# One-hots of a gate scatter: one two-step operation per token, and the second one-hots on VectorE alone

## What was changed

The first one-hots are written per token: compare iota with the token's `i1`, then multiply with its gate, in one `tensor_scalar` whose two scalars are columns of PSUM, with iota read from a copy in PSUM. The second one-hots of all eight tokens are written by VectorE, in two comparisons of four tokens each; GpSimd's and ScalarE's parts are gone, and O2 has one buffer of eight.

```diff
-        O2a = nc.alloc_sbuf_tensor_at("O2a", [P, 4, NK], F16, offset=base_hot + 8 * NK * 4)
-        O2b = nc.alloc_sbuf_tensor_at("O2b", [P, 2, 4, NK], F16, offset=base_hot + 12 * NK * 4)
+        O2 = nc.alloc_sbuf_tensor_at("O2", [P, 8, NK], F16, offset=base_hot + 8 * NK * 4)
...
+        iota_p = ps[:, 3, T:T + NK]
...
-            def hot_second(e):
-
-                o = O2b[:, e % 2, :, :].rearrange("p k n -> p (k n)")
-                act.wait_ge(dist_ready, e + 1)
-                act.activation(o, o, ACT.Square).then_inc(dist2_ready, 1)
-                act.wait_ge(dist2_ready, e + 1)
-                act.activation(o, o, ACT.Relu, bias=ones[:, 0:1], scale=-1.0).then_inc(hot2_ready[1], 1)
...
-            dve.wait_ge(lt_ready, 1)
+            dve.tensor_copy(iota_p, iota).then_inc(gate_packed, 1)
+            dve.wait_ge(gate_packed, 2)
...
-                dve.tensor_tensor(O1[:, 4 * half:4 * half + 4, :], iota4, of_four(i1_l, e, half),
-                                  ALU.is_equal).then_inc(eq_ready, 1)
-
-            def hot_gated(e, half):
-
-                o = O1[:, 4 * half:4 * half + 4, :]
-                dve.wait_ge(eq_ready, 2 * e + half + 1)
-                if e == 0:
-                    dve.wait_ge(gate_packed, 1)
-                dve.tensor_tensor(o, o, of_four(gate_l, e, half), ALU.mult).then_inc(hot_ready, 1)
+                for n in range(4 * half, 4 * half + 4):
+                    t = 8 * e + n
+                    hot = dve.tensor_scalar(O1[:, n, :], iota_p, i1_l[:, t:t + 1], gate_l[:, t:t + 1],
+                                            ALU.is_equal, ALU.mult)
+                hot.then_inc(hot_ready, 1)
+
+            def hot_second(e, half):
+
+                dve.tensor_tensor(O2[:, 4 * half:4 * half + 4, :], iota4, of_four(i2_l, e, half),
+                                  ALU.is_equal).then_inc(hot2_ready[half], 1)
 
             for e in range(ROUNDS):
                 hot_first(e, 0)
-                dve.tensor_tensor(O2a[:, :, :], iota4, of_four(i2_l, e, 0), ALU.is_equal).then_inc(hot2_ready[0], 1)
-                hot_gated(e, 0)
+                hot_second(e, 0)
                 hot_first(e, 1)
+                hot_second(e, 1)
                 if e >= 2:
                     product_round(e - 2)
-                hot_gated(e, 1)
                 if e >= 1:
                     gated_round(e - 1)
...
-            def distance(e):
-                if e >= 2:
-                    pool.wait_ge(gate_mm, 2 * e - 2)
-                pool.tensor_tensor(O2b[:, e % 2, :, :], iota4, of_four(tmp[2], e, 1), ALU.subtract).then_inc(dist_ready, 1)
```

More of the change, by code:

```diff
@@ L163, in two_block_kernel @@
         O1 = nc.alloc_sbuf_tensor_at("O1", [P, 8, NK], F32, offset=base_hot)
-        O2a = nc.alloc_sbuf_tensor_at("O2a", [P, 4, NK], F16, offset=base_hot + 8 * NK * 4)
-        gate_w = nc.alloc_sbuf_tensor_at("gate_w", [P, T], F32, offset=base_hot + 10 * NK * 4)
-        O2b = nc.alloc_sbuf_tensor_at("O2b", [P, 2, 4, NK], F16, offset=base_hot + 12 * NK * 4)
+        O2 = nc.alloc_sbuf_tensor_at("O2", [P, 8, NK], F16, offset=base_hot + 8 * NK * 4)
+        gate_w = nc.alloc_sbuf_tensor_at("gate_w", [P, T], F32, offset=base_hot + 12 * NK * 4)
         gate_h = gate_w[:, :].bitcast(F16).rearrange("p (t x) -> p t x", x=2)
@@ L317, in two_block_kernel @@
         tr_mm, spill_done = sem("tr_mm"), sem("spill_done")
-        lists_ready, lt_mm, lt_ready, exp_in, exp_ready = (
-            sem("lists_ready"), sem("lt_mm"), sem("lt_ready"), sem("exp_in"), sem("exp_ready"))
+        lists_ready, lt_mm, exp_in, exp_ready = sem("lists_ready"), sem("lt_mm"), sem("exp_in"), sem("exp_ready")
         hot2_ready = [sem(f"hot2_ready{i}") for i in range(2)]
-        gm_ready, prod_ready, eq_ready = sem("gm_ready"), sem("prod_ready"), sem("eq_ready")
-        dist_ready, dist2_ready = sem("dist_ready"), sem("dist2_ready")
+        gm_ready, prod_ready = sem("gm_ready"), sem("prod_ready")
         hot_ready, gate_mm, gate_out = sem("hot_ready"), sem("gate_mm"), sem("gate_out")
@@ L899, in _ @@
             act.activation(gate_h[:, :, 1], gate_l, ACT.Copy, scale=GATE_SCALE).then_inc(gate_high, 1)
-            act.activation(tmp[2][:, :], i2_l, ACT.Copy).then_inc(lt_ready, 1)
             early_step(TOP - 2)
@@ L927, in gelu_round @@
                 ins.then_inc(gelu_ready, 1)
-            hot_second(0)
             early_gelu(TOP - 1)
@@ L932, in _ @@
                 hi(C_U + TOP + 3 + e)
-                if e + 1 < ROUNDS:
-                    hot_second(e + 1)
                 gates_out(e)
@@ L1923, in _ @@
                 pool_low(C_U + TOP - 1 + n)
-            pool.wait_ge(lt_ready, 1)
-            def distance(e):
-                if e >= 2:
-                    pool.wait_ge(gate_mm, 2 * e - 2)
-                pool.tensor_tensor(O2b[:, e % 2, :, :], iota4, of_four(tmp[2], e, 1), ALU.subtract).then_inc(dist_ready, 1)
-            distance(0)
             pool_low(C_U + TOP + 2)
-            distance(1)
             for e in range(ROUNDS):
                 pool_low(C_U + TOP + 3 + e)
-                if e + 2 < ROUNDS:
-                    distance(e + 2)
             pool.wait_ge(fin_in, 48)
@@ L2496, in _ @@
                         mm = pe.matmul(ps[:, gate_bank(e) + half, k * P:(k + 1) * P], O1[:, n, :].bitcast(F16).rearrange("p (i x) -> p i x", x=2)[:, :, part],
-                                       (O2a, O2b[:, e % 2])[half][:, k, :], start=(part == 1), stop=(part == 0))
+                                       O2[:, n, :], start=(part == 1), stop=(part == 0))
                     if k == 3:
```

## What the kernel has to compute

```python
ids = jnp.take_along_axis(cand_id, best_j, axis=-1)     # cand_id = i1 * 128 + i2
gates = jax.nn.softmax(best_v, axis=-1)
...
ub = jnp.take(u_tab, ib, axis=0)
a = jnp.einsum('td,ted->te', xb, ub, preferred_element_type=jnp.float32)
w = gb * jax.nn.gelu(a, approximate=False)
vb = jnp.take(v_tab, ib, axis=0)
return jnp.einsum('te,ted->td', w.astype(vb.dtype), vb)
```

## Where the time went without the edit

| what | value |
|---|---|
| median of 3 runs | 1291.79 us |
| the profiled execution's span | 1288.8 us |
| PE, DVE, ACT, POOL busy over the span | 97%, 76%, 59%, 30% |
| first and last gate product (line 2496) start at | 588.3 us, 717.4 us |
| DVE, PE, ACT, POOL busy in 652 to 668 us | 16.00, 16.00, 15.87, 13.81 us |
| first chunk product of a round starts, first gate product of the next starts | 708.85, 711.80 us |
| DVE TENSOR_TENSOR of 128x512 from PSUM (line 1655), 128x256 (line 1694) | 0.685, 0.417 us |
| DVE TENSOR_SCALAR of 128x256 in SBUF, no pointer (line 1052), one pointer (line 1221) | 0.294, 0.352 us |
| granted TensorE clock, all 40 slices | 9 or more tenths |

### One profiled run, no edit

One profiled execution on the slowest core, in us unless ns is written; L12 is line 12 of the kernel. 1 busy time (PEld: TensorE's weight loads), 2 busy tenths in 40 slices (PEclk: granted clock), 3 DMA queues, 4 the chain that ended last, 5 costly groups with the idle time before them and its releaser, 6 DMA issues.

```text
span 1288.8 us, 26239 instructions
## 1 busy us (share of the span) xinstructions
PE 1253.4 (97%) x8596; PEld 1136.5 (88%) x8596; DVE 980.7 (76%) x1851; ACT 756.8 (59%) x1293; POOL 385.8 (30%) x254
## 2 busy tenths in 40 slices
PE   7999999999999989999999999999999999999997
PEld 7999999898999979999999888888888888888885
DVE  6999988997987767997999765656666666666666
ACT  6434454565766655558999645455555555555554
POOL 1189812225160147788888200000000000000000
PEclk9999999999999999999999999999999999999999
DMA  9978876453776245554443565556665556655662
GB/s 374 336 243 258 263 252 224 162 169 111 246 236 210 92 157 177 168 182 146 129 139 122 163 192 184 193 182 227 210 192 184 184 189 195 183 185 185 195 187 74
DMA packets 69344, 248.15 MB, mean 193 GB/s; under 512 B 7968, under 2 KB 8352, under 8 KB 68512
## 3 DMA queue, kind: packets, MB, share of 16 engines
q1 hardware_dynamic: 59920, 213.04, 51.1%
q10 hardware_dynamic: 9360, 34.27, 7.9%
HBM read 244.66 MB, written 2.62 MB: 192 GB/s over the span
## 4 chain that ended last, share of the span: by engine, by line
PE 60%; DVE 8%; ACT 6%; issue 3%; POOL 2%; DMA 0%; DVEq 0%; POOLq 0%; ACTq 0%
PE ps L2525 27%; PE ps L1952 11%; PE ps L2536 10%; PE ps L2538 5%; DVE O L1655 2%; ACT WH L506 2%; DVE O L1646 2%; PE ps L2123 1%; DVE A L1632 1%; ACT A L917 1%; DVE WL L1035 1%; ACT O2b L911 1%; POOL tmp L1891 1%; PE ps L2142 1%; ACT O2b L909 1%
## 5 line engine op out<-in xcount | busy, mean ns | idle before, releaser
L1035 DVE TENSOR_TENSOR WL<-raw,WH 128x1024 fp32r<-128x1024 f32 x320 | 407.1, 1278 | 84.4 <-ACT WH L506 81.1
L506 ACT ACTIVATE WH<-raw 128x1024 fp32r<-128x1024 f32 x392 | 409.8, 1052 | 51.8 <-PE ps L2538 19.6
L1952 PE MATMUL ps<-X,WH 128*128 128x256 f32 x1888 | 349.6, 286 | 2.0 <-DVE WL L1035 1.8
L1952 PEld LDWEIGHTS ps<-X,WH 128*128 128x128 f32 x1888 | 293.4, 192 | 3.1 <-DVE WL L1035 2.4
L1952 PE MATMUL ps<-X,WL 128*128 128x256 f32 x944 | 266.9, 283 | 0.0
L2536 PE MATMUL ps<-X,WH 128*128 128x512 f32 x576 | 205.6, 397 | 0.0
L2525 PE MATMUL ps<-WH,wvL 128*128 128x512 f32 x496 | 195.5, 394 | 0.0
L2525 PE MATMUL ps<-WL,wvH 128*128 128x512 f32 x496 | 195.3, 394 | 0.0
L2525 PE MATMUL ps<-WH,wvH 128*128 128x512 f32 x496 | 195.3, 394 | 0.0
L1918 POOL TENSOR_TENSOR WL<-raw,WH 128x1024 fp32r<-128x1024 f32 x72 | 173.5, 2412 | 59.0 <-ACT WH L506 58.9
L1952 PEld LDWEIGHTS ps<-X,WL 128*128 128x128 f32 x944 | 180.5, 191 | 0.0
(11 more groups left out here) (358 smaller groups left out, 2280.3 us busy)
## 6 DMA issues: line engine op xcount, KB each, us to landing
raw<-stream SPq DMA_DIRECT2D x392, 512.0 KB, 4.2
ada<-adaT ACTq DMA_DIRECT2D x47, 512.0 KB, 4.3
bias<-att_bias ACTq DMA_DIRECT2D x8, 512.0 KB, 4.9
x<-xT ACTq DMA_DIRECT2D x2, 512.0 KB, 5.7
raw<-stream SPq DMA_DIRECT2D x4, 256.0 KB, 5.9
ws<-wsT SPq DMA_DIRECT2D x1, 1024.0 KB, 8.4
lng<-rows SPq DMA_DIRECT2D x1, 1024.0 KB, 7.6
lnb<-rows SPq DMA_DIRECT2D x1, 1024.0 KB, 8.6
```

What stands on the lines that cost most here:

```text
L506: act.activation(WH[:, slot, :], raw[:, slot, :], ACT.Copy).then_inc(h_done, 1)
L1035: dve.tensor_tensor(WL[:, slot, :], raw[:, slot, :], WH[:, slot, :].bitcast(F32), ALU.subtract).then_inc(l_done, 1)
L1952: mm = pe.matmul(out_ap, a(kc), b(kc), start=(first and kc == 0 and i == 0), stop=(last and kc == KC - 1 and i == 2))
```

## Forecast, written ahead of the run

VectorE was taken to set the pace in the 32 rounds, TensorE close behind. Growth of 0.8 us a round, about 0.4 in the first, made some 22 us; less a little for a faster mode, 1312 us, range 1297 to 1321.

## On the chip

The edit cost 1.5% of the run time.

The changed kernel took 1309.7 us (median of 4 runs, 1308.25 to 1311.06) against 1291.3 us before (4 runs): ratio 1.0147, 95% interval 1.0133 to 1.0162, slower by 18.4 us.

What follows compares the result with a forecast made beforehand.

Steps and rivals of the forecast that it cites:

- The price of a small operation: VectorE's 128-element one-hot instructions: 0.13 for elements, 0.06 fixed, 0.12 for two pointers, 0.31 to 0.33 us each.
- the durations of two instructions on a single element: One tiny instruction with two pointers took 0.29 us and one with none 0.17, so a pointer costs 0.06 us.
- one spacing of 0.39 us: A pair with one pointer each took 0.86 us where one takes 0.47, so the pointer cost isn't hidden.
- the break-even of 0.225: VectorE's round: price in us of a small instruction at which eight equal the saved 3.00 - 1.20 us.
- The strongest way to the other side: Pointer reads overlap the previous instruction: small ones 0.20 us apart, round 0.2 us shorter, 1285 us; chance of faster 0.14.
- the forecast's 3.8 us for TensorE's own work: TensorE's work per round, 3.8 us, can't cover VectorE's growth, so all of that is on the path.
- The sum over the rounds: VectorE's round grows by 0.8 us, about 0.4 in the first rounds; some 22 us over 32 rounds.
- The allowance for a faster mode: A little taken off the sum, as 352 ns for a one-pointer instruction on SBUF hints at a faster mode.

## Looking back

### Why the prediction was right

The forecast was 1312 us in a range of 1297 to 1321; 1309.7 us was measured.

**The main cause.** In the 32 gate rounds VectorE was already the engine that set the pace (in the first dozen together with ScalarE), with its instructions back to back, and the change lengthens its queue. A late round was 4.27 us and became 5.13 us, and the rounds together grew from 129.1 to 149.0 us. Before, five one-hot instructions of 512 elements took 5 x 0.60 = 3.00 us of each round; after it, two of them and eight small ones take 2 x 0.60 + 8 x 0.33 = 3.84 us. The work taken from ScalarE and GpSimd bought next to nothing in return: in one 16 us stretch ScalarE went from 15.87 to 8.97 us busy while VectorE stayed at 16.00.

**Which half costs what.** This the forecast had only as one sum. With the second one-hots moved to VectorE alone the kernel took 1303.4 us, and with the two-step operations alone 1295.3, against 1290.6 before. The moved comparison (one more instruction of 0.60 us a round) is 12.8 us of the loss, some 1.9 of them from one instruction held by GpSimd in the profiled execution; the two-step operations are 4.7: they fuse two passes into one and still need 8 x 0.33 = 2.64 us where four wide instructions needed 2.40.

**The price of a small operation.** It was forecast at 0.31 to 0.33 us between two starts (its parts add up to 0.31) and measured 0.33. The parts fit as well: 0.13 for the 128 elements and 0.06 for any instruction were forecast, and with constants instead of the two scalars read through pointers the spacing was 0.20 us; the pointers are the other 0.13, 0.06 to 0.07 each. They had been priced from the durations of two instructions on a single element, and one spacing of 0.39 us had borne the price out. With constants the kernel took 1282.4 us: at 0.20 us, below the break-even of 0.225, the change would have won 0.65%. The read of a pointer's value is not hidden behind the instruction before.

**The strongest way to the other side** was that those reads overlap, with the small operations 0.20 us apart and the kernel at 1285 us. They do not overlap in the real kernel. The run with constants, 0.20 us apart and 1282.4 us, shows that the time given for that case was sound. Its rounds of 3.84 us, set by TensorE, also bear out the forecast's 3.8 us for TensorE's own work, which is too short to hide VectorE's.

**The sum over the rounds.** The forecast had 0.4 us of growth in each of the first dozen rounds, where ScalarE was the slower engine, and 0.8 in the others. By the timelines it was 0.46 us in the mean of the first twelve (rising from 0.3 to 0.7) and 0.82 in the later ones. So both sizes were right. But 12 x 0.4 + 20 x 0.8 is 20.8 us and not the 22 that the forecast made of it. And two things that it left out nearly cancel. In one round a subtraction of VectorE that reads two tensors in SBUF was held by GpSimd's instruction and took 1.88 us instead of 0.43, some 1.5 us of growth. At the two ends of the stage some 1.8 us were won: the first gating multiplication, which had waited 2.03 us for ScalarE, came 4.5 us after the first gate product instead of 5.9, and the last two gating multiplications came 0.4 us closer together. The rounds together grew by 19.9 us. That the forecast of 1312 us lay within 2.3 us of the result is in part luck; its direction and size are not.

**The allowance for a faster mode** had no ground. The forecast took a little off because an instruction with one pointer on 256 elements had taken 352 ns; that one read SBUF, and the change reads iota from PSUM. There an element costs the full 1.05 ns, as between 512 and 256 elements before (0.685 and 0.417 us). With iota in SBUF the small operations were 0.27 us apart when undisturbed, so the mode exists. The Trainium skill, VectorE: DVE Perf Modes, "Why PSUM operands drop a tier", says that fp32 from PSUM gets no such mode; the traces agree, 0.33 against 0.27 us. Yet that kernel took 1331.9 us, since groups of four that ran beside a GpSimd instruction took 2.53 us instead of 1.14. The Trainium skill, SBUF — State Buffer, "SBUF: two separate sides", says that VectorE in a two-port mode and GpSimd take a shared port pair for whole instructions, and whoever is second waits; the traces agree: a single small operation that was started while GpSimd worked took 1.28 us instead of 0.35 and ended 0.09 us after GpSimd's instruction.

### What to carry to other kernels

Find the engine whose queue has no gap in the stage, and count what a change adds to that queue, in distances between starts; work taken off the other engines is worth next to nothing until that queue is shorter: here 35 us less of ScalarE and 32 us less of GpSimd bought hardly any time. Fusing two wide instructions into one narrow instruction per token pays only if the narrow one's fixed part is small: here, with 1.05 ns for an element, 0.20 of its 0.33 us did not depend on its length, and two thirds of that was the reading of two per-partition scalars. Before moving an operand of VectorE into SBUF for its faster mode, look at what GpSimd does in the same stretch.

### What the runs showed of the hardware that was not expected

Reading iota from SBUF made each small operation 0.06 us cheaper and the kernel 22 us slower, with holds of up to 2.4 us beside GpSimd's 2.4 us instructions. The size of that was not expected. Nor was it noticed ahead that the changed kernel has such a hold itself, once, in a subtraction with two inputs in SBUF that took 1.88 us instead of 0.43: the change had moved it in time onto an instruction of GpSimd.

In the changed kernel TensorE's granted clock dropped once inside the rounds. The stretches of the kernel after show it, with the columns as above:

```profile
702.00:703.00 1.00, 0.00 (x0) 0.01 (x1) 1.00 (x3) 1.00 (x2) 0.00 (x0) 1.00 0.94 336
...
704.00:705.00 1.00, 0.27 (x5) 0.28 (x6) 1.00 (x4) 0.00 (x0) 1.00 (x1) 1.00 0.00 0
...
706.00:707.00 1.00, 1.00 (x6) 1.00 (x6) 1.00 (x4) 0.65 (x1) 0.00 (x0) 0.50 0.29 74
707.00:708.00 1.00, 1.00 (x7) 1.00 (x6) 1.00 (x3) 0.00 (x0) 0.00 (x0) 0.50 0.89 332
...
709.00:710.00 1.00, 1.00 (x14) 0.96 (x13) 1.00 (x4) 0.20 (x1) 0.00 (x0) 1.00 0.00 0
```

TensorE had been idle from 702 to 703 and mostly idle from 704 to 705 us, waiting for VectorE (1.38 and 1.11 us before the two groups of gate products), which was late by the held subtraction (line 1655, from 698.97 to 700.85 us). The clock stood at 0.50, that is 1.2 instead of 2.4 GHz, from 706 to 708, and was back at 709. It cost nothing visible: VectorE was busy in every one of these microseconds.
